# A hybrid diffusion block on one core: recurrence scratch, phase tables and base stores placed elsewhere

## Chip, cores and metric

One core of one Trainium2 chip runs the whole block; all data is float32 in HBM at the start and at the end. The metric is the device time of one execution in microseconds, as the median of several runs. Three runs of the kernel before took 1992.86, 1998.6 and 2000.47 us.

## The reference

x is 2048 tokens of 1024 channels, ctx is 256 tokens. Cut to what matters:

```python
h = modulate(rms_norm(x), sh1, sc1) @ w_in          # and the same for ctx
conv_x, conv_b, conv_c, u, q, k, v = split(h)       # 256, 256, 256, 256, 512, 128, 128
y_conv = conv_b * conv3(conv_c * conv_x)
y_ssm  = glu(gelu(d * u + sum over 2 directions of readout(scan(lam_bar, drive(u)))))
y_att  = window_attention(rope(rms(q)), rope(rms(k)), v, k_ctx, v_ctx, sink)
x2 = x + g1 * (concat(y_conv, y_ssm, y_att) @ w_out)
t  = modulate(rms_norm(x2), sh2, sc2)
scores = sigmoid(t @ router_w)                      # 32 experts, the best 4 of each token
out = x2 + g2 * (shared_expert(t) + sum over the 4 of gate * expert(t))
```

The recurrence is complex, with 16 groups of 64 states in each of two directions, and is run over chunks of CH = 8 tokens: 288 chunks (32 of ctx, 256 of x). Within a chunk it is a convolution with small matrices. Between chunks it is a scan whose rotation is taken out first and put back after, by tables of cosine and sine of a phase for each state and chunk: 16 units (two groups in one direction) of 128 states by 288 chunks.

## The kernel before

The kernel writes every instruction by hand on five engines, with semaphores between them; each engine runs its list in order. Most of SBUF is one tensor, `arena`, cut into overlapping tiles by `cut(column, ...)`, so what is alive when is part of the design. `mixT` (column 0, 8 x 2048) collects the three mixers' outputs; channel group k of token n is in column 2048 k + n, so its parts for late tokens stay free for long.

Stages, in order of time:

1. *Preparation.* SP loads four chunks of w_mod, which PE multiplies by silu(c) (L1538); ACT copies the rows out (L721), PE turns them to columns (`mcol_ps`, L1546), and DVE forms scale and shift (`mod_done`, L1063 to L1068). Meanwhile DVE computes the discretised recurrence: powers, the drive matrices `drv`, the readout matrices `cA` (both by `cmul`, L1026 to L1045, in groups of 6 or 7 operations) and, later, its half of the phase table (`phase_table`, L1069). POOL computes the other half of it (L557 to L579). Both are grown by 8 doublings. PE turns `drv` (L1556), ACT copies and stores it (L737, L740).
2. *Projection.* Nine blocks of 256 tokens, block 0 is ctx. ACT's `norm(b)` gives the root mean square, DVE's `scale_x(b)` (L1099) scales x, PE turns it (`turn_x`, L1571), DVE modulates it on the way out of PSUM (`modulate_xT`, L1111). For block b, PE computes the three convolution inputs of two halves (L1578, 96 passes), turns the next block's x, turns the previous block's u, q and k (`turn(b-1)`, L1602 to L1622, copied by DVE's `take_turns`), then u (L1578), and for each of two tiles q (L1667) and k, v (L1674). DVE and ACT take the head norm and rope between them (`head_norm`, L1141 to L1178). A float32 matmul is two passes, and the profile counts passes.
3. After block 0, PE computes the convolution matrices `Kfull` (L1692) with DVE copying each pair of groups out (L1194, L1195); SP stores them as `M_d` (L436), and `cA` as `R_d` (L427).
4. *Attention* with the scans of the 16 units and the second modulation between its steps; that stage reads `drvT_d` and `tab_d` for each unit.
5. *Output.* Eight pairs of tiles: `project_out(pp+1, q)` (L1882) with `turn_x2(pp, .)` (L1896) and `route(pp-1)` (L1906) between; ACT copies tT (L870) and the logits (L876); DVE's `add_mix` makes x2.
6. *Shared expert* (L1931, L1944), whose sum with x2 is stored to `out` as a base (ACT, L893, 16 stores of a tile), while DVE forms the routing tables.
7. *Routed experts.* 95 tiles of 128 rows: POOL gathers (L663), PE turns, multiplies (L1992, L2018, L2026), ACT and DVE copy (L901, L1500), DVE scales (L1517), POOL scatters with addition to `out` (L685). Before the first scatter POOL waits for all 16 base stores; before each scatter for those of the expert before. SP loads weights in a ring of four (L517) and tells PE of each (`announce`).

Of the kernel before, what the change touches and what calls it, by code (L numbers as in the profile page):

```python
# [24 lines left out]
ALU = mybir.AluOpType  # L25
# [26 lines left out]
DOUBLINGS = 8  # L52
MULTS = list(range(CH, -1, -1)) + list(range(0, CH + 1)) + [CH << j for j in range(1, DOUBLINGS + 1)]
# [22 lines left out]
HOLD = 7  # L76
ROWS_IN = 6
# [13 lines left out]
def block_kernel(nc, a, out):  # L91
    ctx = ExitStack()
    with ctx:
# [24 lines left out]
        tab = cut(0, UP, 2, NCHUNK)  # L118
        tab2 = cut(41472, UP, 2, NCHUNK)
        drv = cut(4608, 2, NU, P)  # L120
        Kfull = cut(4608, NG, KW, rows=GH)
        cA = cut(8704, 2, NU, (CH + 1) * GH)
        bbar = cut(13312, 2, NU, GH)
        raw = cut(13824, 4, NU, GH)
        tmpA = cut(14848, 1152)
        tmpB = cut(16000, 1152)
        drvT_st = cut(17152, 2, 512)
        ptmp = cut(18176, 2, UP * 128)
        mask_st = cut(18176, 2 * P)
        mrows = cut(37376, 4, 512, rows=2)  # L130
# [40 lines left out]
        junk2 = cut(48896, 512).bitcast(BF16)  # L171

# [91 lines left out]
        consts_b, tab2_done, tab2_stored = sem("consts_b"), sem("tab2_done"), sem("tab2_stored")  # L264
# [55 lines left out]
        lg_ps, lg_out, sig_done = sem("lg_ps"), sem("lg_out"), sem("sig_done")  # L320
        x2_stored, cst_in, c_ps = sem("x2_stored"), sem("cst_in"), sem("c_ps")
# [10 lines left out]
        zero_done, tables_done, drained = sem("zero_done"), sem("tables_done"), sem("drained")  # L332
# [13 lines left out]
        TAB_STEPS = 1 + 3 * DOUBLINGS  # L346
# [44 lines left out]
        def _(sp):  # L391
# [28 lines left out]
            load_w_in(1)  # L420
            sp.wait_ge(mcol_ps, 1)
            load_x(1)


            sp.wait_ge(mats_done, 2)
            for ri in range(2):
                sp.dma_start(R_d[:, 0:UP, ri, :], cA[:, ri, 0:UP, GH:(CH + 1) * GH]).then_inc(mats_stored, 16)  # L427
                sp.dma_start(R_d[:, UP:NU, ri, :], cA[:, ri, UP:NU, 0:CH * GH]).then_inc(mats_stored, 16)
            load_w_in(2)
            load_x(2)  # L430
            sp.wait_ge(tab2_done, 1)
            sp.dma_start(tab_d[UP:NU].rearrange("u p c n -> p u c n"), tab2).then_inc(tab2_stored, 16)
# [9 lines left out]
            for b in range(NBLK):  # L442
                if b >= 1:
                    if b >= 3:
                        sp.wait_ge(qk_done, TPB * (b - 1))
# [3 lines left out]
                if b >= 1:  # L449
                    store_U(b - 1)  # L450
# [1683 lines left out]
```

## Time and profile before

| | |
|---|---|
| median of three runs | 1998.6 us |
| profiled execution | 1996.48 us, span 1994.6 us |
| mean granted TensorE clock | 0.963 of full |
| PE busy | 1846.3 us, 93% of the span |
| DVE, ACT, POOL busy | 1003.3, 531.1, 510.4 us |
| share of the last chain | PE 77%, DVE 11%, DMA 5%, issue 2%, ACT 2% |
| mean HBM traffic | 120 GB/s over the span |

A span runs from the first to the last instruction on the core; the execution's own time is 1.9 us more. PE's busy share over the whole run says little of a stage: the page's 40 slices have it at 6, 4 and 7 tenths in the first three, and at 5 in a later one.

### The profile page before, as it was taken

To read this page: it belongs to the slowest core of one execution; us is meant where nothing else is said; L and a number is where in the kernel's file an instruction comes from. 1 tells how busy PE (TensorE), PEld (TensorE's weight loads), DVE (VectorE), ACT (ScalarE), POOL (GpSimd) and SP (SyncE) were. 2 spreads that over 40 slices of the span, in tenths; PEclk is the share of its full clock that TensorE was granted. 3 is DMA by queue.
4 is the path that set the end of the run, shared out by engine and by line. 5 is a ranking of instruction groups with operands and counts; after the bars stand their busy time and mean duration, and the time that the engine had idled before them with its cause. 6 is when DMAs were issued, how large, how long until landed. Compare 5 with 4: busy or idle time off the path is not lost.

```text
span 1994.6 us, 27888 instructions
## 1 busy us (share of the span) xinstructions
PE 1846.3 (93%) x9465; PEld 1261.6 (63%) x9465; DVE 1003.3 (50%) x1931; ACT 531.1 (27%) x1337; POOL 510.4 (26%) x608
## 2 busy tenths in 40 slices
PE   6479999999997999998999999985999999999998
PEld 1367677777665666665645555542777777777775
DVE  8944334424326788997312121484455445555554
ACT  1111111011003566664112121200333223333332
POOL 5700000000003555653000000011343445434552
PEclk9679999999997999999999999798999999999999
DMA  8631111010005332002202121209698899889740
GB/s 309 220 93 30 29 30 30 1 29 9 9 6 208 136 103 70 22 23 95 109 22 85 43 85 42 69 22 349 191 275 249 251 244 253 245 248 265 166 128 12
DMA packets 111750, 239.32 MB, mean 120 GB/s; under 512 B 32512, under 2 KB 62208, under 8 KB 106880
## 3 DMA queue, kind: packets, MB, share of 16 engines
q1 hardware_dynamic: 58608, 132.37, 19.0%
q0 software_dynamic: 29936, 94.14, 18.5%
q10 hardware_dynamic: 23072, 11.03, 1.9%
q8 instruction: 84, 1.38, 0.3%
q14 instruction: 50, 0.41, 0.1%
HBM read 174.03 MB, written 79.71 MB: 127 GB/s over the span
## 4 chain that ended last, share of the span: by engine, by line
PE 77%; DVE 11%; DMA 5%; issue 2%; ACT 2%; ACTq 1%; POOLq 0%; POOL 0%; SPq 0%; DVEq 0%
PE banks L2018 13%; PE banks L1578 11%; PE banks L1882 11%; PE banks L2026 7%; PE banks L1667 6%; DVE arena L939 5%; DMA out<-arena 4%; PE banks L1992 3%; PE banks L1755 3%; PE banks L1674 3%; PE banks L1768 3%; PE banks L1906 2%; DVE arena L1111 2%; PE banks L1931 1%; PE banks L1729 1%
## 5 line engine op out<-in xcount | busy, mean ns | idle before, releaser
L2018 PE MATMUL banks<-arena 128*128 x1520 | 345.3, 380 | 0.0
L2018 PEld LDWEIGHTS banks<-arena 128*128 128x128 f32 x1520 | 282.6, 191 | 35.0 <-issue 0.3
L939 DVE TENSOR_TENSOR arena<-arena 128x256 f32<-128x256 f32 (+13 forms) x393 | 253.8, 676 | 15.6 <-PE banks L1951 6.6
L1578 PE MATMUL banks<-arena 128*128 128x256 f32 x1056 | 235.7, 385 | 2.4 <-DVE arena L1111 2.4
L685 POOL DMA_INDIRECT out<-arena x95 | 151.7, 1597 | 310.6 <-DMA out<-arena 167.0
L1882 PE MATMUL banks<-arena 128*128 128x512 f32 x512 | 230.7, 606 | 0.0
L1578 PEld LDWEIGHTS banks<-arena 128*128 128x128 f32 x1056 | 202.8, 193 | 31.2 <-DVE arena L1111 3.0
L901 ACT ACTIVATE arena<-banks,mod,scale 128x128 f32<-128x128 f32 x380 | 142.8, 455 | 230.0 <-PE banks L1992 179.9
L939 DVE TENSOR_TENSOR arena<-banks,arena 128x512 f32<-128x512 f32 (+1 forms) x85 | 54.0, 641 | 292.1 <-PE banks L1882 187.3
L2026 PE MATMUL banks<-arena 128*128 x380 | 178.6, 592 | 0.5 <-ACT arena L909 0.5
L1882 PEld LDWEIGHTS banks<-arena 128*128 128x128 f32 x512 | 97.6, 195 | 113.7 <-issue 113.7
L1517 DVE SCALAR_TENSOR_TENSOR arena<-banks,arena 128x512 f32<-128x512 f32 x190 | 142.2, 751 | 41.2 <-PE banks L2026 30.1
L1500 DVE TENSOR_SCALAR arena<-banks,scale,mod 128x128 f32<-128x128 f32 x380 | 129.8, 404 | 38.7 <-PE banks L1992 28.5
L939 DVE TENSOR_TENSOR arena<-arena,banks 128x128 f32<-128x128 f32 (+1 forms) x111 | 29.9, 269 | 236.7 <-ACT arena L915 236.1
L589 POOL DMA_DIRECT2D arena<-drvT_d x16 | 9.3, 579 | 524.3 <-PE banks L1622 524.3
L1992 PEld LDWEIGHTS banks<-ident,arena 128*128 128x128 f32 x760 | 88.9, 141 | 76.9 <-issue 65.5
L631 POOL TENSOR_SCALAR arena<-arena,rden 128x640 f32<-128x640 f32 (+1 forms) x128 | 98.4, 784 | 137.7 <-DVE rden L1277 137.7
L1992 PE MATMUL banks<-ident,arena 128*128 128x128 f32 x760 | 99.7, 275 | 25.8 <-ACT arena L901 20.2
L1667 PE MATMUL banks<-arena 128*128 128x512 f32 x256 | 112.5, 592 | 0.0
L663 POOL DMA_INDIRECT arena<-x_d,arena x95 | 93.2, 981 | 71.2 <-PE banks L1944 24.8
L792 ACT ACTIVATE arena<-banks,negm 128x640 f32<-128x640 f32 (+1 forms) x128 | 99.5, 778 | 43.7 <-DVE negm L1289 43.7
L1286 DVE TENSOR_REDUCE mx<-banks 128x2 f32<-128x1280 f32 (+1 forms) x64 | 93.3, 1457 | 35.6 <-PE banks L1741 34.7
(248 smaller groups left out, 2350.6 us busy)
## 6 DMA issues: line engine op xcount, KB each, us to landing
arena<-in_w_exp SPq DMA_DIRECT2D x32, 1536.0 KB, 9.1
arena<-in_w_mod SPq DMA_DIRECT2D x12, 2048.0 KB, 8.1
arena<-in_x SPq DMA_DIRECT2D x16, 1024.0 KB, 5.5
x_d<-arena SPq DMA_DIRECT2D x8, 1024.0 KB, 4.0
out<-arena ACTq DMA_DIRECT2D x16, 512.0 KB, 7.2
arena<-in_w_in SPq DMA_DIRECT2D x2, 3072.0 KB, 15.7
arena<-tab_d POOLq DMA_DIRECT2D x16, 288.0 KB, 3.2
arena<-in_w_out SPq DMA_DIRECT2D x1, 4096.0 KB, 12.1
```

The costliest lines, as they stand in the source:

```text
L685: pool.indirect_dma_start(out, bass.IndirectOffsetOnAxis(ap=tok_idx[:, n:n + 1], axis=0), yo[:, n % HOLD], None, bounds_check=SEQ - 1, oob ...
L792: act.activation(Pb[g % 3][:, h, 0:n], lines[:, at:at + n], ACT.Exp, bias=negm[:, g % 2, h:h + 1], scale=SCALE, accum_out=rs[:, g % 2, h:h ...
L901: ins = act.activation(xT[:, n % 2, k], PS[0][:, k * P:(k + 1) * P], ACT.Identity, scale=scale2[:, k:k + 1], bias=mod2[:, k:k + 1])
L939: return dve.tensor_tensor(o, x, z, op)
L1500: ins = dve.tensor_scalar(xT[:, n % 2, 4 + k], PS[1][:, k * P:(k + 1) * P], scale2[:, 4 + k:5 + k], mod2[:, 4 + k:5 + k], ALU.mult, ALU.add)
L1517: dve.scalar_tensor_tensor(out=yo[:, n % HOLD, half], in0=PS[2 + h], scalar=gate[:, n % 4:n % 4 + 1], in1=g2bc[:, half], op0=ALU.mult, op1 ...
L1578: mm = pe.matmul(bank, w_in[:, k, col:col + P], xnT[:, b % 2, k], start=(k == 0), stop=(k == KD - 1))
L1667: mm = pe.matmul(PS[5][:, :], xnT[:, b % 2, k, t * P:(t + 1) * P], w_in[:, k, COL_Q:COL_Q + 512], start=(k == 0), stop=(k == KD - 1))
L1882: mm = pe.matmul(PS[r], mixT[:, k, (TPB * pp + t) * P:(TPB * pp + t + 1) * P], w_out[:, k, half], start=(k == 0), stop=(k == KD - 1))
L1992: mm = pe.transpose(PS[h][:, i * P:(i + 1) * P], xg[:, n % ROWS_IN, (4 * h + i) * P:(4 * h + i + 1) * P], ident[:, :])
L2018: mm = pe.matmul(PS[4 + n % 2][:, 0:2 * EF], xT[:, n % 2, k], w, start=(k == 0), stop=(k == KD - 1))
L2026: pe.matmul(PS[2 + h], hT[:, n % 2], ring[:, bass.ds(at + 2 * D + h * 512, 512)], start=True, stop=True)\
```

## The change

Where the scratch of the preparation lies, and when it is made and stored:

- `drv` and `Kfull` move to column 8192, `cA` into the columns of mixT from token 512 on (`cA_at`), powers get their own tile, and the operands of the tables are copied to `step_cs`.
- DVE computes the first half of the readout matrices after block 0's modulation and the second after block 1's. `scale_x(0)` comes ahead of the wait for the modulation columns.
- The phase tables are all made by POOL, from `mats_done` 2 on: 16 fine and 18 coarse columns by doubling, then for each pair of units the product of the two, stored in 16 DMAs. ACT and DVE wait for the stores in block 3.
- PE turns `drv` in pairs of groups between block 0's projections, and computes the convolution matrices in pieces within block 1. Their stores follow in SP's list within block 1; DVE waits for them before it copies the turns of block 1.
- The third part of w_in is loaded right behind the second.

In the output stage the router's product is formed with r_w stationary, two of the eight channel groups in each of four groups of 32 PSUM rows (`route`); ACT copies the parts out and `fold` adds the four by a matmul with four stacked 32 x 32 unit matrices. In the shared stage SP issues nine base stores and ACT seven.

```diff
+BASE_BY_ACT = range(0, NTILE - 3, 2)
+BASE_BY_SP = [t for t in range(NTILE) if t not in BASE_BY_ACT]
...
+        drv = cut(8192, 2, NU, P)
+        Kfull = cut(8192, NG, KW, rows=GH)
+        powers = [cut(14976 + i * NU * NM, NU, NM) for i in range(2)]
+        def cA_at(ri, d):
+            return cut(2048 * (2 * ri + d) + 512, UP, (CH + 1) * GH)
+        step_cs = cut(15808, 2, NU, DOUBLINGS + 1)
+        fine = [cut(2048 * (1 + i) + 1664, NU, FINE) for i in range(2)]
+        coarse = [cut(2048 * (3 - 3 * i) + 1664, NU, NCHUNK // FINE) for i in range(2)]
+        phase = [cut(19456 + 576 * i, 2, NCHUNK) for i in range(2)]
...
@@ SP
             load_w_in(1)
+            load_w_in(2)
             sp.wait_ge(mcol_ps, 1)
             load_x(1)
...
             for b in range(NBLK):
                 if b >= 1:
+                    if b == 1:
+                        sp.wait_ge(drv_done, 2)
...
                     store_U(b - 1)
+                if b == 1:
+                    store_mats()
...
-            for e in range(RING - 1):
-                announce(e)
+            for n, t in enumerate(BASE_BY_SP):
+                sp.wait_ge(ysh_out, 2 * (t + 1))
+                sp.dma_start(out[t * P:(t + 1) * P, :].rearrange("p (k c) -> p k c", c=P), wide(t))\
+                    .then_inc(base_stored, 16)
+                if n < RING - 1:
+                    announce(n)
@@ POOL
+            pool.wait_ge(mats_done, 2)
...
+            grow(fine, 0, 3, FINE)
+            grow(coarse, 4, 4, NCHUNK // FINE)
+            for j in range(NU // 2):
...
+                pool.tensor_tensor(t0, cc, fc, ALU.mult)
+                link(pool.tensor_tensor(t1, cs, fs, ALU.mult))
+                if j >= 1:
+                    pool.wait_ge(tab_stored, 32 * j)
+                link(pool.tensor_tensor(o[0], t0, t1, ALU.subtract))
+                pool.tensor_tensor(t0, cs, fc, ALU.mult)
+                link(pool.tensor_tensor(t1, cc, fs, ALU.mult))
+                link(pool.tensor_tensor(o[1], t0, t1, ALU.add))
+                for i in range(2):
+                    pool.dma_start(tab_d[us, :, i, :].rearrange("u p n -> p u n"), phase[i]).then_inc(tab_stored, 16)
@@ ACT
+            mod_row(0)
+            mod_row(1)
+            act.wait_ge(unit_cs, 1)
+            norm(0)
+            mod_row(2)
+            mod_row(3)
+            drive_out(0)
+            drive_out(1)
...
                         act.wait_ge(cb_ps, n + 1)
-                        act.wait_ge(tab_stored, 16)
+                        if b == 3:
+                            act.wait_ge(mats_stored, 16 * 12)
+                            act.wait_ge(tab_stored, TAB_STORES)
...
                 if b == 0:
-                    act.wait_ge(pool_step, TAB_STEPS)
+                    drive_out(2)
+                    drive_out(3)
...
+                    if b == 0:
+                        drive_out(4 + 2 * t)
+                        drive_out(5 + 2 * t)
+                        norm(1 + t)
...
+                act.wait_ge(part_ps, pp + 1)
+                if pp >= 2:
+                    act.wait_ge(lg_ps, pp - 1)
+                act.activation(part[:, pp % 2], PS[6][:, 0:BLK], ACT.Copy).then_inc(part_out, 1)
                 act.wait_ge(lg_ps, pp + 1)
...
-            for t in range(NTILE):
+            for t in BASE_BY_ACT:
@@ DVE
+            modulate_xT(0)
+            readout_mats(0)
+            head_norm(0, 0)
+            scale_x(1)
+            head_norm(0, 1)
+            modulate_xT(1)
+            readout_mats(1)
+            scale_x(2)
...
             for b in range(1, NBLK):
-                    if b == 1:
-                        dve.wait_ge(mats_stored, 16 * 12)
-                        dve.wait_ge(tab_stored, 16)
+                    if b == 3:
+                        dve.wait_ge(tab_stored, TAB_STORES)
...
+                    if b == 2:
+                        dve.wait_ge(mats_stored, 16 * 12)
                     take_turns(b - 1)
+                if b == 1:
+                    for q in range(3):
+                        conv_mats(q)
                 head_norm(b, 0)
+                if b == 1:
+                    for q in range(3, 6):
+                        conv_mats(q)
                 if b + 2 < NBLK:
                     scale_x(b + 2)
+                if b == 1:
+                    for q in range(6, 8):
+                        conv_mats(q)
                 head_norm(b, 1)
+                if b == 1:
+                    skip_mats()
@@ PE
             turn_x(0)
+            pe.wait_ge(drv_done, 2)
+            turn_drive(0)
+            turn_drive(1)
             for b in range(NBLK):
...
                     turn(b - 1)
+                    if b == 1:
+                        conv_mats(0)
+                        conv_mats(1)
...
+                if b == 1:
+                    conv_mats(2)
                 if b == 0:
+                    turn_drive(2)
+                    turn_drive(3)
...
+                        if b == 1:
+                            conv_mats(3 + 2 * t)
...
+                    if b == 0:
+                        turn_drive(4 + 2 * t)
+                        turn_drive(5 + 2 * t)
+                    if b == 1:
+                        conv_mats(4 + 2 * t)
+                        if t == 1:
+                            conv_mats(7)
...
             def route(pp):
+                if pp >= 1:
+                    pe.wait_ge(part_out, pp)
+                for j in range(2):
+                    for g in range(4):
+                        k = 4 * j + g
+                        mm = pe.matmul(PS[6][NR * g:NR * (g + 1), 0:BLK], r_w[:, k, :], tT[:, k, pp * BLK:(pp + 1) * BLK],
+                                       start=(j == 0), stop=(j == 1))
+                mm.then_inc(part_ps, 1)
+            def fold(pp):
+                pe.wait_ge(part_out, pp + 1)
...
                 for t in range(TPB):
+                    mm = pe.matmul(PS[7][:, t * NR:(t + 1) * NR], part[:, pp % 2, t * P:(t + 1) * P], four[:, :], start=True, stop=True)
...
                     if q == 0 and pp >= 1:
                         route(pp - 1)
+                    if q == 2 and pp >= 1:
+                        fold(pp - 1)
```

## Rows read from the trace of the kernel before

**Rows 1.** Chain that ended last, 0 to 170 us: start us, us, what
```profile
42.22 3.21 DVE arena L939 x2
...
69.43 1.49 DVE scale L1066
...
94.39 2.37 DVE arena L939 x2
```

**Rows 2.** Timeline of PE: start us, us, what, count, idle before and releaser
```profile
44.93 1.12 PE L1546 MATMUL banks<-ident,arena 2*128 2x2 f32 x16 [0.77 <-ACT arena L721]
45.98 1.09 PE L1556 MATMUL banks<-ident,arena 128*128 128x128 f32 x8
...
75.81 1.97 PE L1571 MATMUL banks<-ident,arena 128*128 128x128 f32 x8 [17.62 <-DVE arena L1099]
...
81.20 7.17 PE L1578 MATMUL banks<-arena 128*128 128x256 f32 x32 [1.30 <-DVE arena L1111]
...
115.45 2.65 PE L1692 MATMUL banks<-arena 64*16 64x128 f32 x32 [0.72 <-DVE arena L939]
...
132.85 23.30 PE L1578 MATMUL banks<-arena 128*128 128x256 f32 x96 [1.09 <-DVE arena L1111]
...
191.86 20.88 PE L1578 MATMUL banks<-arena 128*128 128x256 f32 x96
```

**Rows 3.** Timeline of DVE, the first 240 us
```profile
71.35 4.41 DVE L1099 TENSOR_SCALAR arena<-arena,rstd 128x1024 f32<-128x1024 f32 x2
77.03 1.90 DVE L1111 TENSOR_SCALAR arena<-banks,scale,shift 128x256 f32<-128x256 f32 x4 [1.28 <-PE banks L1571]
...
126.00 1.42 DVE L1099 TENSOR_SCALAR arena<-arena,rstd 128x1024 f32<-128x1024 f32 x2
128.69 1.90 DVE L1111 TENSOR_SCALAR arena<-banks,scale,shift 128x256 f32<-128x256 f32 x4 [1.28 <-PE banks L1571]
...
184.68 2.49 DVE L939 TENSOR_TENSOR arena<-arena 128x640 f32<-128x640 f32 x4
...
199.03 0.42 DVE L939 TENSOR_TENSOR arena<-banks,arena 128x256 f32<-128x256 f32 x1 [1.54 <-PE banks L1578]
```

**Rows 4.** Timeline of ACT, the second row copy
```profile
29.09 0.59 ACT L721 ACTIVATE arena<-banks 2x512 f32<-2x512 f32 x1 [6.28 <-PE banks L1538]
```

**Rows 5.** Timeline of POOL, three elementwise operations
```profile
54.40 2.17 POOL L574 TENSOR_TENSOR arena<-arena 128x512 f32<-128x512 f32 x1
...
80.35 0.63 POOL L573 TENSOR_TENSOR arena<-arena 128x256 f32<-128x256 f32 x1
...
1324.17 1.27 POOL L647 TENSOR_TENSOR arena<-arena 128x512 f32<-128x512 f32 x1 [19.16 <-ACT arena L890]
```

**Rows 6.** Timeline of SP's queue, the stores of the convolution matrices
```profile
125.91 8.88 SPq L436 DMA_DIRECT2D M_d<-arena  x8
```

**Rows 7.** Timeline of PE: second modulation, then the output stage
```profile
686.49 1.95 PE L1789 MATMUL banks<-arena,silu_c 128*32 128x128 f32 x64
...
1090.94 9.97 PE L1882 MATMUL banks<-arena 128*128 128x512 f32 x16
...
1188.69 3.65 PE L1906 MATMUL banks<-arena 128*128 128x32 f32 x32
...
1252.54 5.98 PE L1906 MATMUL banks<-arena 128*128 128x32 f32 x32 [1.58 <-ACT arena L870]
```

**Rows 8.** Base stores: ACT's queue, PE's waits, one stretch, POOL's first scatter and waits
```profile
1346.69 43.97 ACTq L893 DMA_DIRECT2D out<-arena  x16
...
PE banks L1992 <- ACT arena L901: 20.2, 1, 20.2
...
1374.00:1382.00 8.00, 0.00 (x0) 0.00 (x0) 0.00 (x0) 0.00 (x0) 1.53 (x4) 0.66 1.02 347
...
1407.34 1.64 POOL L685 DMA_INDIRECT out<-arena  x1 [11.47 <-DVE arena L1517]
...
POOL out L685 <- DMA out<-arena: 41.1, 6, 10.1
```
A wait row has us in all, times, longest; the stretch row has the busy time of PE, weight load, DVE, ACT and POOL, the granted clock, the share of the DMA engines and GB/s.

More of the change, by code:

```diff
@@ L171, in block_kernel @@
         junk2 = cut(48896, 512).bitcast(BF16)
+        part = cut(20480, 2, BLK)
+        four = sb("four", [P, NR])
         wsh = cut(37376, 3, D)
@@ L718, in _, with mod_row @@
             act.activation(SM[5], SM[0], ACT.Sin, scale=0.5).then_inc(trig_done, 1)
-            for n in range(4):
+            def mod_row(n):
                 act.wait_ge(wmod_used, n + 1)
                 act.activation(mrows[:, n], PS[7 * (n % 2)][0:2, :], ACT.Copy).then_inc(mrow_out, 1)
-            act.wait_ge(unit_cs, 1)
             def norm(b):
@@ L730, in norm, with drive_out @@
                 act.activation(ss[:, b % 2], ss[:, b % 2], ACT.Sqrt, scale=1.0 / D, bias=eps[:, :]).then_inc(std_done, 1)
-            norm(0)
-            for q in range(8):
+            def drive_out(q):
                 act.wait_ge(drvT_ps, q + 1)
@@ L1547, in _, with turn_drive @@
             mm.then_inc(mcol_ps, 1)
-            pe.wait_ge(ident_in, 32)
-            pe.wait_ge(drv_done, 2)
-            for q in range(8):
+            def turn_drive(q):
                 if q >= 2:
@@ L1555, in _, with conv_mats @@
                     ri, u = (4 * q + i) // NU, (4 * q + i) % NU
-                    mm = pe.transpose(PS[1 + q % 2][:, i * P:(i + 1) * P], drv[:, ri, u], ident[:, :])
+                    mm = pe.transpose(PS[2 + q % 2][:, i * P:(i + 1) * P], drv[:, ri, u], ident[:, :])
                 mm.then_inc(drvT_ps, 1)
+            def conv_mats(q):
+                if q == 0:
+                    pe.wait_ge(mats_done, 2)
+                    pe.wait_ge(xn_out, 4 * 3)
+                if q == 1:
+                    pe.wait_ge(cx_out, 2)
+                    pe.wait_ge(cc_out, 2)
+                if q >= 2:
+                    pe.wait_ge(K_out, q - 1)
+                for gi in range(2):
+                    rows = slice(NS * gi, NS * gi + NS)
+                    for d in range(2):
+                        u = d * UP + q
+                        cols = slice(d * P, (d + 1) * P)
+                        lo = 0 if d == 0 else GH
+                        for ri in range(2):
+                            mm = pe.matmul(PS[2 * (q % 2) + gi][0:GH, cols], bbar[rows, ri, u], cA_at(ri, d)[rows, q, lo:lo + P],
+                                           start=(ri == 0), stop=(ri == 1))
+                mm.then_inc(K_ps, 1)
             def turn_x(b):
@@ L1924, in _ @@
             route(NPP - 1)
+            fold(NPP - 1)
             def shared_in(tb, m):
```

209 lines of the change are left out of this document (76 added, 133 removed).

## The prediction, made before the result was known

> **What bounds the kernel now.** Read first the PE idle row by row in the timeline, then the chain of waits for who ended each gap, then the timelines of the engines named, and last the stretch table of the shared stage. PE is what the end waits for nearly everywhere, so only the places where PE stands still, or does work that can be done in fewer passes, are worth time. There are three. (1) The start. The modulation columns are transposed at 44.93, but the first block's transposes begin at 75.81 and block 1 only at 132.85; in between the chain lies mostly on DVE [rows 1, 2]: the recurrence matrices until 69.4, the scaling of x, then the phase table (94.39 is a piece of it) and the convolution matrices. (2) Each pair of tiles in the output stage has 32 router passes of 32 columns, 3.65 us, and a late one of these took 5.98 [rows 7]. (3) Between the shared expert and the first routed tile PE waits 20.2 us for ACT, whose queue is issuing 16 base stores for 43.97 us [rows 8].
>
> **Start, block 0.** Nothing the change touches comes before the modulation columns: four chunks of w_mod and 64 matmuls, done at 46.05 (44.93 + 1.12) [rows 2]. The DVE drive products end at 42.2 [rows 1]; without the POOL table beside them they end no later. ACT squares block 0 after the second row copy (29.7 [rows 4]) instead of the fourth, some 4 us of work, so the scaling of x, behind the drive products (1.42 for both tiles when POOL is quiet, 4.41 when it isn't [rows 3]), is done at 43.8. After the columns come four small DVE operations; one took 1.49 beside POOL [rows 1], now it has no POOL neighbour: 0.7 in all. PE therefore turns block 0 at 46.8, not at 75.8: **29.0 us** earlier.
>
> From there the old kernel needed 57.0 us to block 1 (75.81 to 132.85). Now: 5.4 for the transposes and their copies (75.81 to 81.20), u columns 7.2, two drive transposes 2.2 (1.1 each [rows 2]), k and v of tile 0 in 3.6 (16 passes of the u kind, half of 7.2), two more 2.2, tile 1 3.6, two more 2.2. That is 26.4, and PE is at 73.2. Side by side DVE does the first half of the readout matrices: 7 operations of 1152 elements; 1024 elements took 1.18 each with POOL quiet [rows 1], so 9.3 in all, 52.2 to 61.5, before k of tile 0 exists (65.2). The late chain here is ACT: key norm of tile 0, two drive copies and their stores, norm of block 1, then DVE's scaling at about 73.4; then the key norm of tile 1 until about 75.4 and the eight copies of block 1 (rows like 1.90 for four [rows 3]) until 80.0. So 33.2 instead of 57.0: **23.8 us** less. The weights hold this up only if they land late: w_in's third part now queues behind the second, not past the first column wait; 7.3 MB at the 347 GB/s that all engines moved later [rows 8] is 21 us, begun at 30 and shared with the last w_mod chunk, well before 80.
>
> **Block 1.** It took 59.0 (132.85 to 191.86). Its first 96 passes took 23.30 at a clock that had fallen, so 2 may go; I leave them. Added on PE: 8 groups of convolution matmuls, 2.65 for two [rows 2], 10.6. On DVE they cost under 1.7 each (PE's pairs of 2.65 never waited over 0.72 for DVE's copies [rows 2]). Two of them are late: the fourth's copy stands behind the head norm of tile 2 when PE asks for it before its sixth group, and PE must have the last one's before block 2. I count 2.6 for both. With 10.6 + 2.6 the block is 72.2: **-13.2**. Block 2 then starts at 80.0 + 72.2 = 152.2, against 191.9: 39.7 earlier.
>
> **Blocks 2 and 3.** Two costs the old trace doesn't contain. First, DVE may not copy block 1's turns (into mixT over the drive scratch) before 12 matrix stores land. Their order opens after block 1's second head norm, 161 to 163; 12 issues at 1.11 (eight took 8.88 [rows 6]) end at 176, landing about 5 later, 181; PE has turned block 3's x and wants the copies at 178. Queued behind the waiting copy is only DVE's head norm of block 2; behind the stores on SP are the rope and x loads of the next block, needed 30 us later. Bounds 0 to 10; I take 3. Second, POOL's table now runs beside head norms. Row by row: DVE's copies out of PSUM cost 1.90 for four at 77.03 with POOL busy and at 128.69 with POOL quiet [rows 3]; SBUF scaling goes from 0.71 to 2.2; DVE and POOL rows of similar length run one for one. For head norm's SBUF operations (four took 2.49 [rows 3]) I take +0.7 each beside POOL's 576-element operations; about 14 in a block make +10, of which 6.8 are covered (DVE takes block 2's first product at 199.03, 7.0 after the block's start; PE misses it after four groups of 3.45, at 13.8). So 3.5 a block, 7 for two; bounds 0 and 26. One more 2 for clock lost between short groups (bounds -2 and 6). Start in all: 39.7 - 3 - 7 - 2 = **28 us** gained, bounds 12 and 41.
>
> A page bears on this. The Trainium skill, SBUF — State Buffer, section Who interferes with whom, says that a DVE operation with two SBUF inputs and a GpSimd one that reads SBUF exclude each other for the whole instruction. The copies from PSUM in rows 3 and the 1.49 us of a 16-element operation in rows 1 agree; my 0.7 is the softer reading, the full wait is a rival below.
>
> **The table's own due time.** POOL starts when the second readout half is done (about 89) instead of 21. Growing 16 + 18 columns: seven rounds of six operations of 32 to 128 elements, at most the 0.63 of 256 elements [rows 5] each, some 20 us. Then 8 pairs of 6 operations of 576: 512 elements took 1.27 free and 2.17 beside DVE [rows 5]; I take 1.42, plus 2 for stores and links: 84, plus 10 for DVE's share, and 3 to land: 206. ACT and DVE ask in block 3, which starts at 152.2 + 58 + 5 = 215, and PE stops on DVE's product at 229. Covered by 23 us; at 2.17 for every operation it is 89 + 20 + 8 x (6 x 2.17 + 2) + 3 = 232, a stall of 3.
>
> **Output stage.** The router is turned round: r_w is stationary, 16 passes of 256 columns in four 32-row groups of the output. The modulation matmuls are built so, four column groups of 32: 64 passes of 128 columns took 1.95 [rows 7], 30 ns each, where a 256-column pass alone takes 224 (7.17 for 32 [rows 2]). So 60 ns per pass, 1.0 us, plus a fold of 4 passes of 32 columns at 110: 0.45. In place of 3.65: **-2.2** for six groups, 13. If the groups didn't overlap, 16 x 0.224 + 0.45 = 4.0, +0.4 each. The added ACT copy of the parts is waited for only by the fold two projections later, and ACT's wait for the fold stands ahead of the next tT copies; PE needs the first of these after another 6.9: covered. The tail is chained: route, turned x2, copies, route, copy, fold. The old row of 5.98 hides the scaling of the last pair, which will now be what is late; I take 3.5. Clock: the 512-column group after a router row at 1090.94 took 9.97 [rows 7], the same work as the 7.17 of rows 2; with the thin passes ahead of it gone I take 3 for that one and none for others. Sum **19**, bounds -3 and 27.
>
> **Base stores.** ACT keeps 7 of 16, SP takes 9. At 43.97 / 16 = 2.75 each its last seven would end at 1366 + 3, in step with the shared matmuls, so ACT is free at about 1369; it copies the first turned rows at 1372.5 instead of 1390.8. PE gains 18, and 2 at the first tile's clock (0.66 in the wait [rows 8]). But the engines moved 347 GB/s at a share of 1.02 while nothing else ran: bytes, not issues, end the stores, around 1391. POOL's first scatter needs all 16 landed; it went at 1407.34 [rows 8], 16.5 after ACT's first copy; its yo would now be ready at 1389, so it moves 14 to 16. Between 1512 and 1640 POOL waits 41.1 for scatters to land [rows 8], so PE is only just fed there, so the smaller shift counts: **15**, bounds 6 and 20.
>
> The Trainium skill, Trainium Kernel Development and Optimization, section Key Constraints, says that issuing from several engines saves only issue time, as all queues share the 16 DMA engines. The 1.02 share agrees, and it's why scatters don't move by the full 18.
>
> **Sum.** 28 + 19 + 15 = 62. The profiled execution took 1996.5 (span 1994.6), so 1934.5; it stands 2.1 under the median of the runs, 1998.6. Forecast **1935**, own range 1920 to 1952.
>
> **Rivals.** *POOL and DVE exclude each other fully.* Each of some 14 DVE operations a block waits a whole 1.42: 20, less 6.8, 13 a block, 26 instead of 7; the table later by 10. 1935 + 19 = 1954, to 1965 with a late table. For: SBUF scaling grew 1.5 per operation [rows 3]; against: at 42.22 two operations of 1152 elements took 3.21 in the midst of POOL's table, 0.27 each over the free rate [rows 1]. *The scatters don't move.* The landing of the base stores is split over two queues and mixed with gathers; if the first scatter stays near 1407 the 15 go: 1950. *The column groups don't overlap* with full 128-row weights: 1955; rows 7 speak against. *Slower than before:* the broadcast 576-element operations on POOL are slow. The table lands at 128 + 48t for a time t each, the stall in block 3 begins at t = 2.1 and reaches 62 at t = 3.4; at t = 4 it lands at 320, 91 late, and the kernel takes 2026. 3.4 is 5.9 ns per element; the slowest row at this size is 2.17 for 512, 4.2 ns [rows 5], so this is small. *That the start doesn't shorten:* if the clock stayed at half through blocks 0 and 1, about 20 more: 1955.
>
> **Chances.** Forecast 0.60; full exclusion 0.14; scatters 0.12; column groups or clock 0.09; POOL table late 0.05, of which 0.03 is slower than before, 0.02 near it. The range 1912 to 1962 holds about 0.8: its low end takes both the covered contention (+7) and the clock back. What can be told from no change here is 0.5%, 10 us: faster 0.95, same 0.02, slower 0.03.
>
> **What would show it.** Right: PE transposes block 0 near 47, block 1's columns near 80, block 2 near 152; no ACT or DVE wait on tab_d in block 3; route near 1 us; PE's 20 us wait for ACT gone; POOL's first scatter about 15 earlier relative to the shared stage. Wrong: block 2 after 165, POOL operations of 576 elements over 2.1, a DVE wait over 10 on the matrix stores, routes near 3.6, or a later PE wait on gathers over 15 in all.

## The result, and the profile after

The changed kernel takes 1943.9 us (median of four runs, 1935.3 to 1948.2), the kernel before 1998.0 beside it: a ratio of 0.973, 95% interval 0.968 to 0.977, so 54 us less where 62 were forecast; the median lies 9 over the 1935 of the forecast and inside its own range of 1920 to 1952. Five more runs later gave 1940.9, ratio 0.972 (0.969 to 0.975). The profiled execution took 1935.3 (span 1933.5, granted clock 0.977 where it was 0.963), the shortest of the nine, so that its nearness to 1935 says little.

Four marks divide both traces. The gain at a mark is what was won since the mark before it; in brackets is the part of the change that it is put down to:

| us | before | after | gained between the marks | forecast |
|---|---|---|---|---|
| first output projection | 990.6 | 959.8 | 30.8 (start) | 28 |
| first shared matmul | 1271.2 | 1218.4 | 22.0 (output stage) | 19 |
| POOL's first scatter | 1407.3 | 1346.3 | 8.2 (base stores) | 15 |
| last instruction | 1994.6 | 1933.5 | 0.1 | 0 |

From the page of the kernel after, busy time of the engines and the heads of the chain that ended last:

```profile
PE 1814.9 (94%) x9369; PEld 1228.6 (64%) x9369; DVE 978.4 (51%) x1884; ACT 533.1 (28%) x1345; POOL 537.4 (28%) x669
...
PE 80%; DVE 7%; DMA 6%; ACT 2%; issue 2%; SPq 1%; ACTq 0%; POOLq 0%; POOL 0%; DVEq 0%
```

PE lost 31 us of busy time (1846.3 to 1814.9) and 30 of idle time; DVE's part of the chain went from 11% to 7%. Start of the kernel after, PE's timeline (columns as in [rows 2]):

```profile
45.73 1.68 PE L1632 MATMUL banks<-ident,arena 128*128 128x128 f32 x8 [0.93 <-DVE scale L990]
...
142.92 1.50 PE L1617 MATMUL banks<-arena 64*16 64x128 f32 x16 [1.89 <-DVE arena L990]
...
152.08 20.96 PE L1639 MATMUL banks<-arena 128*128 128x256 f32 x96 [1.68 <-issue]
...
186.06 1.89 PE L1661 MATMUL banks<-ident,arena 128*32 128x128 f32 x8 [8.99 <-DVE arena L1153]
```

Block 0 is turned at 45.7, block 2 starts at 152.1 where it was 191.9 [rows 2]: the 39.7 of the forecast. Then PE stands 9 us. DVE's timeline names why, and SP's queue what was slow:

```profile
134.65 1.41 DVE L990 TENSOR_TENSOR arena<-arena,hrs 128x640 f32<-128x640 f32 x1
136.09 5.51 DVE L990 TENSOR_TENSOR arena<-arena 128x640 f32<-128x640 f32 x4
...
155.77 5.51 DVE L990 TENSOR_TENSOR arena<-arena 128x640 f32<-128x640 f32 x4
161.31 1.51 DVE L990 TENSOR_TENSOR arena<-ident,pack 16x256 f32<-16x256 f32 x1
162.85 0.41 DVE L990 TENSOR_TENSOR arena<-arena 16x256 f32<-16x256 f32 x1
...
185.32 1.28 DVE L1153 COPY arena<-banks 32x512 f32<-32x512 f32 x2 [8.03 <-DMA M_d<-arena]
```

```profile
168.05 13.31 SPq L446 DMA_DIRECT2D M_d<-arena  x8
```

The four operations of a head norm take 5.51 beside POOL's table, 2.49 without [rows 3]; the two 16x256 operations from 161.31 on add the skip term, which finishes `Kfull` (`skip_mats`), and only then may SP store. SP issues the four stores of the readout matrices first and then these eight, which take 13.3, not 8.9 [rows 6], and DVE's copy of block 1's turns waits 8.0 for them. POOL's timeline shows the table:

```profile
103.74 1.16 POOL L609 TENSOR_TENSOR arena<-arena 128x576 f32<-128x576 f32 x1
104.98 1.40 POOL L612 TENSOR_TENSOR arena<-arena 128x576 f32<-128x576 f32 x1
...
160.68 1.86 POOL L615 TENSOR_TENSOR arena<-arena 128x576 f32<-128x576 f32 x1
...
187.94 1.47 POOL L617 DMA_DIRECT2D tab_d<-arena  x2 [0.30 <-POOL arena L615]
```

It is all issued by 189.4, before block 3; nobody waits for it there. In the output stage, PE's timeline answers to [rows 7]:

```profile
1085.11 1.07 PE L1970 MATMUL banks<-arena 128*32 128x256 f32 x16
1086.11 7.13 PE L1945 MATMUL banks<-arena 128*128 128x512 f32 x16
...
1100.39 0.53 PE L1980 MATMUL banks<-four,arena 128*128 128x32 f32 x4
...
1208.22 1.12 PE L1959 MATMUL banks<-ident,arena 128*128 128x128 f32 x4 [3.99 <-DVE arena L1420]
```

A route is 1.07 and a fold 0.53 where 3.65 stood, and the group behind the route takes 7.13, not 9.97. The last row is of the tail, where PE now waits 4.0 for the scaling of the last pair (L1420). Around the base stores, to be read beside [rows 8], first the timelines of ACT's and SP's queue and of POOL, then PE's wait, then a stretch of 10 us:

```profile
1295.33 30.03 ACTq L944 DMA_DIRECT2D out<-arena  x7
...
1296.52 44.26 SPq L546 DMA_DIRECT2D out<-arena  x9
...
1346.28 1.64 POOL L723 DMA_INDIRECT out<-arena  x1 [15.72 <-DMA out<-arena]
```

```profile
PE banks L2067 <- ACT arena L952: 6.3, 1, 6.3
```

```profile
1310.00:1320.00 10.00, 9.22 (x23) 3.85 (x22) 7.94 (x12) 0.00 (x0) 0.67 (x1) 1.00 1.10 344
```

From its first store to its last ACT is held for 30 us by seven, 4.3 each, where sixteen took 2.75 each. Over both queues the sixteen took 45.5 us (1295.33 to 1340.78) where one queue took 44.0: the split frees ACT sooner, and doesn't make the stores faster. PE's wait falls from 20.2 to 6.3, but the first scatter now waits 15.7 for the landing itself, with all DMA engines busy (share 1.10).

### The profile page after: what moved, and what is told of

It reads as the page before. It is cut to its first block, busy times and chain, and to the rows that moved or that the text cites. A ratio compares the mean times of both kernels' runs of the same rounds, so it can differ in the third digit from the quotient of the medians.

```text
span 1933.5 us, 27724 instructions
## 1 busy us (share of the span) xinstructions
PE 1814.9 (94%) x9369; PEld 1228.6 (64%) x9369; DVE 978.4 (51%) x1884; ACT 533.1 (28%) x1345; POOL 537.4 (28%) x669
## 4 chain that ended last, share of the span: by engine, by line
PE 80%; DVE 7%; DMA 6%; ACT 2%; issue 2%; SPq 1%; ACTq 0%; POOLq 0%; POOL 0%; DVEq 0%
PE banks L2093 15%; PE banks L1945 11%; PE banks L1639 11%; PE banks L2101 7%; PE banks L1738 5%; PE banks L2067 4%; PE banks L1818 3%; PE banks L1831 3%; PE banks L1747 3%; DMA out<-arena 3%; DVE arena L990 2%; PE banks L2006 2%; DVE arena L1140 1%; PE banks L1792 1%; PE banks L2019 1%
## 5 line engine op out<-in xcount | busy, mean ns | idle before, releaser
L723 POOL DMA_INDIRECT out<-arena x95 | 152.2, 1602 | 314.3 <-DMA out<-arena 198.4
L990 DVE TENSOR_TENSOR arena<-arena 128x256 f32<-128x256 f32 (+10 forms) x345 | 229.6, 694 | 15.1 <-PE banks L2026 6.9
L1945 PE MATMUL banks<-arena 128*128 128x512 f32 x512 | 224.8, 593 | 0.0
L1561 DVE SCALAR_TENSOR_TENSOR arena<-banks,arena 128x512 f32<-128x512 f32 x190 | 142.3, 751 | 39.7 <-PE banks L2101 31.4
L1738 PE MATMUL banks<-arena 128*128 128x512 f32 x256 | 112.7, 593 | 0.0
L852 ACT ACTIVATE arena<-banks 128x512 f32<-128x512 f32 x140 | 83.7, 598 | 96.5 <-PE banks L1818 86.3
```

The costliest lines, as they stand in the source:

```text
L723: pool.indirect_dma_start(out, bass.IndirectOffsetOnAxis(ap=tok_idx[:, n:n + 1], axis=0), yo[:, n % HOLD], None, bounds_check=SEQ - 1, oob ...
L990: return dve.tensor_tensor(o, x, z, op)
L1561: dve.scalar_tensor_tensor(out=yo[:, n % HOLD, half], in0=PS[2 + h], scalar=gate[:, n % 4:n % 4 + 1], in1=g2bc[:, half], op0=ALU.mult, op1 ...
L1738: mm = pe.matmul(PS[5][:, :], xnT[:, b % 2, k, t * P:(t + 1) * P], w_in[:, k, COL_Q:COL_Q + 512], start=(k == 0), stop=(k == KD - 1))
L1945: mm = pe.matmul(PS[r], mixT[:, k, (TPB * pp + t) * P:(TPB * pp + t + 1) * P], w_out[:, k, half], start=(k == 0), stop=(k == KD - 1))
```

## The experiments

My theory was the sum of the forecast with its three terms; the rivals were that the parts help or hinder each other, that POOL's table costs more than it shows, and that the base stores are bound by their bytes. The ratios are to the kernel before, with 95% intervals.

**Each part alone.** The new router on the kernel before; the split of the base stores on the kernel before; both of these (so that only the start is as before).

```diff
# route_alone: route, fold, part and four of the change, in the kernel before
# base_alone: BASE_BY_ACT and BASE_BY_SP, in the kernel before
+            for n, t in enumerate(BASE_BY_SP):
+                sp.wait_ge(ysh_out, 2 * (t + 1))
+                sp.dma_start(out[t * P:(t + 1) * P, :]...)
# start_undone: both
```

> The kernel before with only the router turned round (route, fold, part, four). Theory: 16 passes of 256 columns in four column groups take 1.07 us and the fold 0.53, in place of 3.65, and the slow 512-column groups behind the router rows (9.97, 8.81, 8.55 against 7.03 before) go with the thin passes: the stretch from the first output projection to the first shared matmul goes from 280.6 to about 258.5, the time from 1998.0 to 1976. Rival: the slow groups are chance and not tied to the router passes: they come back, the stretch is about 264, the time 1982.

> The kernel before with only the base stores split (seven by ACT, nine by SP). Theory A (as in the forecast): ACT's first routed copy moves from 44.7 us after the first shared down matmul to about 31, and POOL's first scatter is then late for the base stores' bytes, not for their issue; gain 10, time 1988. Rival B: all of PE's 18 us count and the time is 1979. Rival C: the scatter chain gives nothing, 1997.

> The changed kernel with the whole of the first stages as before: router and base stores changed alone. Theory: the three parts add up, so this gives the two late parts, 22 + 10, and 1966; the start is then worth 1966 less the changed kernel's 1944, 22 to 31. Rival: the early start is given back later (the routed stage or the attention stage wait for something with its own time), and this comes within 10 us of the changed kernel.

Measured: 0.989 (0.984 to 0.993) for the router, 1976.1 us; 0.996 (0.994 to 0.998) for the split, 1990.1, which is 7 us (3 to 12) and excludes my 15; 0.987 (0.983 to 0.992) for both, 1969.8. By the ratios that is 22.8 and 7.4 us, 30 in sum, and 25.6 for both in one kernel: within the intervals the parts add up, and the rest of the 54, some 29, is the start. From first output projection to first shared matmul the two kernels with the new router take 258.6 each, the two without it 280.6 and 278.4.

**The columns of the table.** A kernel in which POOL computes only the first pair's table and stores that for all eight: the table of the other pairs is left out, and with it POOL's wait for its earlier stores.

```diff
-                pool.tensor_tensor(t0, cc, fc, ALU.mult)
+                if j == 0:
+                    pool.tensor_tensor(t0, cc, fc, ALU.mult)
...
```

> The changed kernel without the work of POOL's phase table for 7 of 8 pairs of units: the first pair's product is made and stored for all of them, so the 16 stores stay but come within some 30 us (the scans then run with wrong phases in the same time). Theory (POOL and DVE share a port): DVE's head norm in block 1 takes 2.5 for its four operations again instead of 5.5, PE's waits of 1.9 and 1.7 in block 1 go, K_done comes 4 to 7 us earlier, and DVE's wait for the matrix stores falls from 8.0 to under 3; block 3 starts some 7 to 10 us earlier. Rival (the stores themselves are slow beside the table's stores and the x loads): head norm is faster but the wait for the matrix stores stays above 6.

Measured: 0.963 (0.959 to 0.967), 1924.6 us. DVE's timeline of this kernel, where POOL is done at 123.6:

```profile
155.80 2.49 DVE L989 TENSOR_TENSOR arena<-arena 128x640 f32<-128x640 f32 x4
158.32 0.41 DVE L989 TENSOR_TENSOR arena<-ident,pack 16x256 f32<-16x256 f32 x1
...
178.47 2.67 DVE L1152 COPY arena<-banks 32x512 f32<-32x512 f32 x4 [1.14 <-DMA M_d<-arena]
```

In block 1 the contention costs PE one wait of 1.9 (at 142.92 above), which is gone here. That block 2 starts at 152.11 with POOL quiet and at 152.08 with POOL busy hides this: here block 1 began 1.3 later and one group of convolution matmuls took 4.03 in place of 2.40. The larger cost comes one block later: `Kfull` is complete 4 us sooner, the wait for its stores is 1.1 and not 8.0, and block 3 starts at 211.5 and not at 219.3. The time is some 16 us under the changed kernel's by the means of the runs (10 to 22), of which these 8 are a part; where the rest arises is not shown.

**The stores.** Four stores of the readout matrices need not wait for `Kfull`; in one kernel SP issues them at 87 us, where their product is done.

```diff
+                if b == 1:
+                    store_readout()
                 if b >= 1:
                     store_U(b - 1)
```

> The changed kernel with the four stores of the readout matrices issued as soon as these are made (after mats_done 2, near 86 us) and not behind the convolution matrices. Theory: the 8.0 us for which DVE waits at block 2's start on the 12 stores is made of their issue, 4.8 of it by the four readout stores; the wait falls to about 3, block 3 starts 5 us earlier, time 5 less. Rival: the wait is set by the landing of the last convolution store in a busy queue, which doesn't move: under 2 us gained.

Measured: 0.966 (0.964 to 0.969), 1929.1 us. From DVE's timeline:

```profile
162.85 3.13 DVE L996 TENSOR_TENSOR arena<-ident,pack 16x256 f32<-16x256 f32 x1
166.01 1.51 DVE L996 TENSOR_TENSOR arena<-arena 16x256 f32<-16x256 f32 x1
...
181.85 1.28 DVE L1159 COPY arena<-banks 32x512 f32<-32x512 f32 x2 [2.51 <-DMA M_d<-arena]
```

DVE's wait for the matrix stores fell from 8.0 to 2.5. But block 3 began at 219.7, no earlier than at first: the two 16x256 operations took longer beside POOL's, and `Kfull` was complete 4 us later. The edit need not be the cause of that, for the unchanged kernel's second trace (below) has the same two durations, with a wait of 11.2 and block 3 at 225.5. The time fell by more than the start can explain: 11.7 us by the means, against the nine runs of the changed kernel (6 to 18); the longest of its four, 1935.7, stands beside the shortest of the nine. By its trace the gain lies behind the first scatter (582.4 us to the end, the shortest of all), where this edit does nothing. So the gain is measured, and where it arises is not shown.

The last runs put the disputed operation itself to the test: the addition of the skip term, ahead of the second head norm and not behind it; the same with the early stores; and the changed kernel again beside them.

```diff
# skip_first; skip_r is this and the edit of r_early
+                if b == 1:
+                    skip_mats()
                 head_norm(b, 1)
-                if b == 1:
-                    skip_mats()
```

> The changed kernel, word for word, once more, as the neighbour of the three below. If its runs of 1935.3 to 1948.2 us were scatter of the routed stage and nothing else, its blocks start where they did (77, 152, 219), the first shared matmul at 1218, and only the stretch from there to the end (715.1 us in the profiled run) differs. Expected: median between 1935 and 1946, a ratio to the kernel before of 0.970 to 0.974. If instead the difference between executions lies in the start or the output stage, these marks move.

> One edit on the changed kernel: DVE adds the skip term to Kfull (the operation that lets SP's matrix stores begin) ahead of block 1's second head norm and not behind it. Theory A, the stores are late because that head norm runs beside POOL's table and the add stands behind it: the add ends near 154 and not 163, the twelve stores land near 176, DVE's wait for them of 8.0 us falls under 1, and block 3 starts near 211 and not 219.3; the head norm ends 1 later. Median 6 to 9 us under the changed kernel's. Rival B, the stores are slow by their bytes while the engines are taken by loads and by POOL's table stores (eight issues took 13.3 us, not 8.9): they take still longer when they start beside block 2's loads, and DVE still waits 4 or more; gain under 4. Rival C, the time comes back later (scatter and gather waits of the routed stage): block 3 is 8 earlier and the whole run less than 3.

> The edit of the run before and the four stores of the readout matrices moved to where their product is done (near 87 us). Under theory A the wait is gone already, so this adds nothing: block 3 near 211, median within 3 us of skip_first. Under rival B it is what removes the rest of the wait: another 4 to 8 us. In an earlier run the readout stores alone, moved so, took DVE's wait from 8.0 to 2.5 us without an earlier block 3, because the head norm and the add met POOL's operations instead; with the add ahead of the head norm that can no longer delay the stores.

Measured: the changed kernel 1940.9; `skip_first` 1934.7, 0.969 (0.967 to 0.972); `skip_r` 1930.7, 0.967 (0.964 to 0.970). By means and spreads of these runs, side by side, `skip_first` is 7.1 us under the changed kernel (2.4 to 11.9), `skip_r` 9.8 (5.6 to 14.0); between the two the runs don't decide. DVE's, PE's and SP's queue's timelines of `skip_first`, and last SP's queue in `skip_r`:

```profile
150.07 2.96 DVE L990 TENSOR_TENSOR arena<-ident,pack 16x256 f32<-16x256 f32 x1
153.06 0.41 DVE L990 TENSOR_TENSOR arena<-arena 16x256 f32<-16x256 f32 x1
...
176.95 2.66 DVE L1153 COPY arena<-banks 32x512 f32<-32x512 f32 x4
...
209.99 15.27 PE L1639 MATMUL banks<-arena 128*128 128x256 f32 x70
```

```profile
157.32 13.25 SPq L446 DMA_DIRECT2D M_d<-arena  x8
```

```profile
155.25 8.86 SPq L443 DMA_DIRECT2D M_d<-arena  x8
```

The copy at 176.95 has no wait before it, and block 3 starts at 209.99, as theory A said (211). This was the shortest of its six executions, with block 1 begun 1.4 earlier; in `skip_r` block 1 began at 77.61 and block 3 at 211.75, again without a wait. SP's eight issues were as slow as before (13.25), now with room behind them, so rival B falls as it was put: the wait doesn't stay, and an earlier `Kfull` is enough to remove it. Its premise stands, though. In `skip_r`, where the four readout stores had gone out at 86, the eight issues took 8.86, the 1.11 each of the forecast, and in `r_early` 10.42; with these four just ahead of them they took 11.31 without POOL's table stores (`no_table`) and 13.25 with. So slow issues and a late `Kfull` both went into the 8.0, and either edit takes most of it. The changed kernel's second trace shows how wide this term is. DVE's timeline:

```profile
163.66 3.12 DVE L990 TENSOR_TENSOR arena<-ident,pack 16x256 f32<-16x256 f32 x1
166.81 1.51 DVE L990 TENSOR_TENSOR arena<-arena 16x256 f32<-16x256 f32 x1
...
191.32 1.28 DVE L1153 COPY arena<-banks 32x512 f32<-32x512 f32 x2 [11.18 <-DMA M_d<-arena]
```

In this execution block 1 began 1.7 later, the two small operations met POOL's and took 4.6 together where the first trace had 1.9, the wait was 11.2 and block 3 began at 225.5. My expectation there, that executions differ only in the routed stage, was wrong. Over the six traces with this start the wait was 6.6 to 11.2, 9.0 in the mean, and three times over the 10 that the forecast had named as a sign of being wrong.

**The router's form.** The changed kernel with its router in one column group: the same passes of 256 columns, all eight channel groups added in PSUM.

```diff
-                for j in range(2):
-                    for g in range(4):
-                        mm = pe.matmul(PS[6][NR * g:NR * (g + 1), 0:BLK], ...)
+                for k in range(KD):
+                    mm = pe.matmul(PS[6][0:NR, 0:BLK], ...)
```

> The changed kernel with the router's eight channel groups summed in one group of 32 PSUM rows, so that no two passes can run side by side; the fold adds one part. Theory: each of the eight route groups takes 16 x 0.216 = 3.5 us instead of 1.07, the output stage is 19 longer, time 19 more. Rival (the gain came from moving 256 columns instead of loading 128 x 128 weights for 32): no longer than 1.5 each, time within 4.

Measured: 0.981 (0.978 to 0.985), 1957.1 us; the output stage takes 278.0 and not 258.6. PE's timeline:

```profile
1091.11 3.64 PE L1968 MATMUL banks<-arena 128*32 128x256 f32 x16
```

The passes cost 3.64 against 1.07, so in four column groups they run 3.4 times as fast: that they overlap is shown. The one-group kernel has none of the groups of 10 us either, with as much PE time in its router as the kernel before, but in 16 passes of 256 columns and not 32 of 32. Behind the router's rows of 32 columns three groups of 512 columns took 9.97, 8.81 and 8.55 before, and three took 10.04, 8.81 and 8.67, elsewhere, with the split alone. The first of them in two stretches of 4 us, from the stretch table of the kernel before:

```profile
1090.90:1094.90 4.00, 4.00 (x7) 1.87 (x7) 0.00 (x0) 0.22 (x1) 0.00 (x0) 0.50 0.00 0
1094.90:1098.90 4.00, 4.00 (x8) 1.62 (x7) 0.00 (x0) 0.00 (x0) 0.00 (x0) 0.77 0.00 0
```

The granted clock is 0.50, the lower of its two levels (1.2 GHz), right behind the router's row; at the same place after the change it is 1.00 throughout. What in the 32 short passes goes with the fall no run separates.

**The base stores.** The weights of the last two experts of the ring loaded after the stores and not ahead of them; all sixteen issued by SP; all sixteen by ACT, in the changed kernel.

```diff
# w_late
-            for e in range(RING):
+            for e in range(2):
                 load_expert(e)
# all_sp
-BASE_BY_ACT = range(0, NTILE - 3, 2)
+BASE_BY_ACT = range(0, 0)
# base_undone
+BASE_BY_ACT = range(NTILE)
```

> The changed kernel with the weights of experts 2 and 3 loaded behind the base stores on SP and not ahead of them. Theory (bytes bound the stretch): 3 MB less ahead of the base stores is 9 us at 340 GB/s, so ACT is through with its seven stores some 6 to 9 us earlier, its first routed copy comes 5 to 6 earlier, POOL's first scatter 7 to 9 earlier and the end 5 to 8. Rival: issue bounds it (ACT's queue takes 30 us for seven stores whatever else runs): no change.

> The changed kernel with all 16 base stores on SP, none on ACT. Theory: ACT's first routed copy comes right after the first turned rows, 5 to 6 us earlier than in the changed kernel, but the base stores still land when their bytes are through, so POOL's first scatter stays within 3 us and PE gives the 5 us back in later waits for gathers: end within 3 us. Rival: PE's early start is kept: 5 to 6 less.

> One part of the change undone: all sixteen base stores are issued by ACT again, the start and the router stay changed. My forecast had 15 us for this part. The two comparisons so far (7.4 for the part alone on the kernel before; 6.3 between the kernels with the new router with and without it) say 6 to 9. Theory A (ACT free earlier, but the scatter chain gives part of it back): first shared matmul unchanged at 1218, PE's wait for ACT's first copy back at 20 us instead of 6, first scatter 9 to 14 later, end 5 to 10 later: median 1946 to 1953. Rival B (my forecast's 15 holds when the stage comes earlier): 1955 or more. Rival C (the part is worth nothing, the scatters set the end): within 3 us of the changed kernel.

Measured: `w_late` 0.972 (0.970 to 0.975), `all_sp` 0.973 (0.971 to 0.975), both as the changed kernel; `base_undone` 0.977 (0.974 to 0.980), 1952.5 us, by means 10.9 over the changed kernel measured beside it (5.7 to 16.1). This interval still holds my 15, which the split alone excludes; between the two kernels with the new router and the old start the split is worth 5 by means (-3 to 13). ACT's queue and POOL's first scatter, from the timelines of `w_late`:

```profile
1294.84 23.20 ACTq L947 DMA_DIRECT2D out<-arena  x7
...
1339.98 1.64 POOL L726 DMA_INDIRECT out<-arena  x1 [11.45 <-DMA out<-arena]
```

and of `base_undone`:

```profile
1364.02 1.64 POOL L719 DMA_INDIRECT out<-arena  x1 [13.69 <-issue]
```

With 3 MB less ahead of them ACT's same seven issues take 23.2 and not 30.0, and the longest of them 4.6 and not 11.4: an issue is held up by the bytes that are under way. In `all_sp` ACT issues nothing and copies its first rows 102.4 us after the stage's start (107.2 in the changed kernel), and the first scatter still comes at 130.0 (127.9): an ACT that is free still earlier is worth nothing. Over all kernels, counted from the first shared matmul, the first scatter comes at 136.2, 138.1 and 141.2 with sixteen stores by ACT, and at 127.9 to 128.3 in eight of the nine traces with the split as it is (125.5 in `one_group`): 10.4 earlier in the mean of the eight. From there to the end the kernel before took 587.3 us, the changed one 587.2 and 586.3, the others between 582 and 594, with no difference between the kernels with and without the split that stands out of this spread. So a gain ahead of the first scatter is read there, and single executions differ behind it by up to 12 us. `w_late`, whose scatter came 6 earlier, gave it back: 592.7 to the end, PE waiting 11.3 for gathered rows where it waited 6.6. Which scatter or gather takes it, I did not settle.

## Why the forecast was nearly right, step by step

*Start, block 0 and 1.* Turned at 45.7 (46.8 forecast), block 1 at 77.4 (80.0), block 2 at 152.08 (152.2). ACT's chain was the late one, as said; from block 0's turn to block 1 it took 31.6 and not 33.2. Block 1 then took 74.7 and not 72.2, its two late groups 1.9 and 1.7 and not 2.6 together, so that the hit at block 2 is two misses that cancel: luck.

*POOL beside DVE.* The price was right: (5.51 - 2.49) / 4 = 0.76 for each SBUF operation of 640 elements, 0.7 forecast, and 576 elements cost POOL 1.16 and 1.40 (1.42). The step from there to 7 us failed: I let PE miss products of the head norm in blocks 2 and 3. In this trace it missed none there, as by 212 DVE's head norm took 2.49 again, and one in block 1, 1.9 at 142.92; in the second trace it missed one in block 1 (1.1) and one in block 2 (1.1).

*The matrix stores.* The mis-sized term: 3 forecast with bounds 0 and 10, 8.0 and 11.2 measured. I had opened SP's order at 161 to 163 (163.3 came) and then priced eight issues at 1.11 each by the quiet row; they took 13.3, behind the four readout stores, and the landing came at 185 and not 181. In the first trace that is nearly the whole miss. In the second the order opened at 168.3: what opens it is an operation of 16x256 elements, which I had not priced at all. It takes 0.41 alone and between 1.27 and 3.13 beside POOL. The Trainium skill, SBUF — State Buffer, section Who interferes with whom, says that a DVE operation with two SBUF inputs and a GpSimd one that reads SBUF contend for a port that one holds alone, and that whoever issues first has it for its whole instruction. Here my softer reading holds for the 640-element operations, at 0.76 each in the mean, and not for the small one: the 2.6 to 2.7 that it lost at most is two of POOL's operations. The 1.49 us of rows 1 that I had set beside that page is an operation with one SBUF tensor as input and no case of this sentence. So the contention's 7 and the stores' 3 were largely one term, 9 in this trace and 14 in the next (block 2's length over the 58 of the forecast), on a path that I had filed under stores.

*The table's due time.* Issued by 189.4, forecast 206 landed, due at 229: covered.

*Start in all.* Six traces with this start have block 3 at 221.6 in the mean (218.4 to 225.5), four with the old one at 249.9: 28.3, forecast 28. The right sum of a term too small and two too large (contention in blocks 2 and 3, and the 2 for clock) is luck. My bounds of 12 and 41 were too narrow for their own terms as well: 39.7 less 10, 26 and 6 is below 0.

*Output stage.* 22.0 for 19. The six routers with their folds save 22.7 - 6 x 1.60 = 13.1 (13), the tail 3.4 (3.5). The clock term was short: all three slow groups went, some 6 and not 3.

*Base stores.* The failed term: 15 forecast, 8.2 in this pair, 10.4 over all, 7 for the part alone. I let ACT's seven issues end in step with the shared matmuls, at 2.75 each, a rate taken from sixteen issues of one queue; with two queues asking, ACT's take 4.3 each, and ACT is free after 30.0 us and not about 22 (1347 to 1369). So PE's wait shrank by 14, not by 18 and 2 more; and of these 5.7 went again, 3.0 to matmuls that ran longer and 2.7 to later waits, by PE's busy time behind the shared expert (588.0 of 622.7 us before, 591.0 of 614.4 after). The Trainium skill, Trainium Kernel Development and Optimization, section Key Constraints, says that several issuing engines save only issue time; the trace agrees with the shared engines, as sixteen stores took 45.5 us over two queues and 44.0 over one; and a queue's issue time itself grew with the bytes under way, so ACT was spared less of it than the count promised.

*Rivals.* Full exclusion, scatters that don't move, groups that don't overlap, a slow table: none came; the second is the nearest, by the 8 to 10 us in place of 15.

Open: the marks give 61 us, by the means of the terms as well (28.3 + 22.0 + 10.4), the timed runs 54 to 55. The changed kernel's traces show two sources of spread, block 3's start and the stretch behind the first scatter; I can't say which makes up the six. Its second trace is 55.5 shorter than the one before the change (1939.1 against 1994.6). The start was tested only as a whole: what each of its moves gives is read from the marks of the traces, and no run undoes one of them alone.

## What to carry to other kernels

When an elementwise job moves beside another engine's, follow the operations that open a queue or a store, not only those that feed the bound engine: behind a 0.4 us operation and the twelve stores that it opens DVE waited 7 to 11 us, and one reordered line, measured, gave 7 of them back. Price a DMA issue by a row taken under the load that it will meet. And look for a later mark behind which the traces before and after take the same time (here the first scatter, 587 us from the end in both, 582 to 594 over all kernels): a gain ahead of it should show there, and what shows only behind it, as in `r_early`, needs a run of its own.

## What the runs showed of the hardware that I had not expected

- An operation of 16x256 elements on DVE took 0.41 us alone and up to 3.13 beside POOL's of 1.2 to 1.4, over seven times as long, while one of 128x640 went from 0.62 to 1.38 in the mean.
- The issue of a 512 KB store took ACT 2.8 us in the mean with one queue asking and 4.3 with two, of which single ones took 13.0 and 11.4; with 3 MB of loads taken away 3.3, the longest 4.6.
- Eight issues of matrix stores took 8.86 us, and 13.25 with four larger stores just ahead of them in the same queue.
- 16 passes of 256 columns into 32-row outputs took 1.07 us over four column groups and 3.64 in one.
- In each of the two traces with the old router three groups of 512 columns took 8.6 to 10.0 us; in the output stage of the twelve with the new passes none did.
